# A different order of work in the opening and around the norm of each FFN, in a two-layer hybrid decoder trunk

### What is the reference?

```python
def rms_norm(x, g):
    y = x * lax.rsqrt(jnp.mean(x * x, axis=-1, keepdims=True) + EPS)
    return y * g

def swiglu(h, w_gate, w_up, w_down):
    return (jax.nn.silu(h @ w_gate) * (h @ w_up)) @ w_down

for i in range(2):
    x = x + 0.5 * swiglu(rms_norm(x, ffn1_norm[i]), ffn1_w_gate[i], ffn1_w_up[i], ffn1_w_down[i])
    h = rms_norm(x, mix_norm[i])
    z = h @ w_in[i]
    # three branches of z (windowed attention, gated MLP, pooling), each projected and gated, summed: merged
    x = x + merged @ w_out[i]
    x = x + 0.5 * swiglu(rms_norm(x, ffn2_norm[i]), ffn2_w_gate[i], ffn2_w_up[i], ffn2_w_down[i])
return rms_norm(x, final_norm)
```

### What does the change do?

The load of the first unit's four weight quarters is issued right behind the first of six small vector loads, instead of behind all six. In the first ScalarE sequence the copies of x out of PSUM (`keep(1)`) and the weight quarters stand later, behind the inputs. In each FFN the splitting of the third unit's weights stands ahead of the square root and the reciprocal, on both ScalarE and VectorE. The ones matmul stands behind 18 matmuls of the second unit, no longer behind 12.

```diff
--- before.py
+++ after.py
@@ -280,6 +280,13 @@
             counts = dict(split_made=Count())
 
 
+            def first_quarters():
+                counts["split_made"].next()
+                for q in range(D_PAIRS):
+                    a = slice(q * 2 * UNIT_N, (q + 1) * 2 * UNIT_N)
+                    sp.dma_start(raw[0][:, a].rearrange("p (k n) -> p k n", n=UNIT_N),
+                                 ffn1_w_gate[0].rearrange("(k p) n -> p k n", p=P)[:, 2 * q:2 * q + 2, 0:UNIT_N]).then_inc(first_loaded[q], 16)
+
             row = 0
             for vec in (ffn1_norm, final_norm, mix_norm, ffn2_norm, b_gate, c_scale):
                 if len(vec.shape) == 1:
@@ -290,6 +297,8 @@
                     src = vec.rearrange("l k p -> (l k) p")
                 sp.dma_start(vectors[row:row + src.shape[0], :], src).then_inc(gains_loaded if vec is ffn1_norm else vectors_loaded, 16)
                 row += src.shape[0]
+                if vec is ffn1_norm:
+                    first_quarters()
 
             def load(parts):
 
@@ -320,11 +329,6 @@
                         for k0, k1 in DOWN_K:
                             load([view(w_down, layer, half * (2 * UNIT_N) + d * UNIT_N, UNIT_N, k0, k1)])
 
-            sp.wait_ge(split_made, counts["split_made"].next())
-            for q in range(D_PAIRS):
-                a = slice(q * 2 * UNIT_N, (q + 1) * 2 * UNIT_N)
-                sp.dma_start(raw[0][:, a].rearrange("p (k n) -> p k n", n=UNIT_N),
-                             view(ffn1_w_gate, 0, 0, UNIT_N, 2 * q, 2 * q + 2)).then_inc(first_loaded[q], 16)
             load.slot = 1
 
             for layer in range(DEPTH):
@@ -445,7 +449,7 @@
                 for at, (c, k) in enumerate(order):
                     if c == 0 and need:
                         need(k)
-                    if at == 4 and pause:
+                    if at == 6 and pause:
                         pause()
                     a = slice(k * UNIT_N + c * P, k * UNIT_N + (c + 1) * P)
                     b = slice((x_k0 + k) * S, (x_k0 + k + 1) * S)
@@ -837,10 +841,10 @@
                     if not (first and not last):
                         split()
                     counts["unit"].next()
+                    split(k_next)
+                    counts["unit"].next()
                     if first:
                         root()
-                    split(k_next)
-                    counts["unit"].next()
 
                     act.wait_ge(evacuated[0], counts["ev0"].next())
                     nc.scalar.activation(gs[:, :], gs[:, :], ACT.Silu).then_inc(silu_made, 1)
@@ -906,13 +910,13 @@
             first_input(1, 0)
             first_input(1, 1)
             first_weights(1)
-            keep(1, side_evacuated[1])
-            first_weights(2)
             first_input(2, 0)
             first_input(2, 1)
-            first_weights(3)
+            first_weights(2)
             first_input(3, 0)
             first_input(3, 1)
+            first_weights(3)
+            keep(1, side_evacuated[1])
             keep(2, evacuated[1])
             slot[0] = 1
             split()
@@ -1235,10 +1239,14 @@
                     if not (first and not last):
                         split()
                     if first:
+
+                        split(k_next)
                         inverse_root(False)
                     done()
                     evac(0, scaled(two(gs[:, :]), 0))
-                    step(k_next)
+                    if not first:
+                        split(k_next)
+                    done()
                     v_ = evac(1, scaled(two(us[:, :]), 1))
 
                     dve.wait_ge(evacuated[1], v_)
```

### What does the profiler show before the change?

How to read it: one execution, slowest core, us unless ns; L and a number is a source line. 1 busy time by engine, 2 the same in 40 slices (tenths; PEclk the granted TensorE clock), 3 DMA queues, 4 the chain that set the end, 5 groups by cost and what they waited for, 6 DMA issues and landing times.

```text
span 2355.8 us, 26278 instructions
## 1 busy us (share of the span) xinstructions
PE 2337.0 (99%) x10990; PEld 1931.7 (82%) x10990; DVE 1078.0 (46%) x1030; ACT 703.1 (30%) x647; POOL 27.7 (1%) x58
## 2 busy tenths in 40 slices
PE   8999999999999999999999999999999999999998
PEld 6888888887888888888888888888878888888887
DVE  5444435555544554443344443365554455444433
ACT  4222222333522332222232222223344223222221
POOL 4000000000000000000000000000000000000000
PEclk9999999999999999999999999999999999999999
DMA  4233233332222323332333323332212232333231
GB/s 146 94 101 107 81 98 112 92 88 63 69 88 85 125 93 95 97 103 86 97 96 101 106 90 98 98 112 81 81 50 77 91 123 90 99 97 107 85 98 67
DMA packets 231324, 221.66 MB, mean 94 GB/s; under 512 B 4208, under 2 KB 229600, under 8 KB 231264
## 3 DMA queue, kind: packets, MB, share of 16 engines
q1 hardware_dynamic: 225744, 215.29, 29.0%
q10 hardware_dynamic: 5520, 5.51, 0.7%
HBM read 218.69 MB, written 2.10 MB: 94 GB/s over the span
## 4 chain that ended last, share of the span: by engine, by line
PE 97%; DVE 2%; ACT 1%; DMA 0%; issue 0%; SPq 0%; DVEq 0%; ACTq 0%
PE psum L453 83%; PE psum L660 6%; PE psum L594 2%; PE side L678 1%; PE side L707 1%; PE side L453 1%; PE psum L465 1%; DVE rstd L1230 1%; PE side L694 0%; PE side L689 0%; DVE w_lo L1130 0%; PE side L604 0%; PE side L576 0%; DMA raw<-in_ffn_w_gate_dram 0%; PE side L478 0%; PE side L615 0%
## 5 line engine op out<-in xcount | busy, mean ns | idle before, releaser
L453 PE MATMUL psum<-h_hi,w_hi 128*128 128x512 f32 x1968 | 769.4, 391 | 1.7 <-DVE w_lo L1130 1.4
L453 PE MATMUL psum<-h_hi,w_lo 128*128 128x512 f32 x1968 | 765.8, 389 | 0.0
L453 PE MATMUL psum<-h_lo,w_hi 128*128 128x512 f32 x1968 | 765.7, 389 | 0.0
L1130 DVE TENSOR_TENSOR w_lo<-raw,w_hi 128x2048 fp32r<-128x2048 f32 (+2 forms) x223 | 468.3, 2100 | 345.2 <-ACT w_hi L783 344.6
L783 ACT ACTIVATE w_hi<-raw 128x2048 fp32r<-128x2048 f32 (+2 forms) x223 | 391.9, 1757 | 611.3 <-PE psum L453 588.7
L453 PEld LDWEIGHTS psum<-h_hi,w_hi 128*128 128x128 f32 x1968 | 369.4, 188 | 80.9 <-DVE w_lo L1130 3.4
L453 PEld LDWEIGHTS psum<-h_lo,w_hi 128*128 128x128 f32 x1968 | 369.5, 188 | 77.5 <-issue 1.4
L453 PEld LDWEIGHTS psum<-h_hi,w_lo 128*128 128x128 f32 x1968 | 369.4, 188 | 77.1
L453 PE MATMUL psum<-act_hi,w_lo 128*128 128x512 f32 x704 | 273.9, 389 | 0.0
L453 PE MATMUL psum<-act_hi,w_hi 128*128 128x512 f32 x704 | 273.9, 389 | 0.0
L453 PE MATMUL psum<-act_lo,w_hi 128*128 128x512 f32 x704 | 273.9, 389 | 0.0
(11 more groups left out here) (209 smaller groups left out, 1883.7 us busy)
## 6 DMA issues: line engine op xcount, KB each, us to landing
raw<-in_ffn_w_up_dram SPq DMA_DIRECT2D x44, 1024.0 KB, 5.3
raw<-in_ffn_w_gate_dram SPq DMA_DIRECT2D x43, 1024.0 KB, 5.3
raw<-in_w_in_dram SPq DMA_DIRECT2D x42, 1024.0 KB, 5.3
raw<-in_ffn_w_down_dram SPq DMA_DIRECT2D x32, 1024.0 KB, 5.1
raw<-in_ffn_w_down_dram SPq DMA_DIRECT2D x16, 768.0 KB, 4.4
raw<-in_w_in_dram SPq DMA_DIRECT2D x24, 512.0 KB, 4.2
raw<-in_w_out_dram SPq DMA_DIRECT2D x8, 1024.0 KB, 5.1
raw<-in_w_proj_b_dram SPq DMA_DIRECT2D x8, 512.0 KB, 3.4
```

What stands on the lines that cost most here:

```text
L453: mm = nc.tensor.matmul(dst[:, c * S:(c + 1) * S], l[:, a], r[:, b], start=first and k == ks[0] and n == 0, stop=last and k == ks[-1] and ...
L1130: nc.vector.tensor_tensor(w_lo[s][:, a], raw[s][:, a], w_hi[s][:, a].bitcast(F32), ALU.subtract).then_inc(split_made, 1)
```

### How long did it take before?

| what | value |
|---|---|
| time, median of 3 runs | 2359.03 us (2358.94 to 2359.18) |
| the profiled execution: time, span of its trace | 2357.66 us, 2355.8 us |
| TensorE matmuls busy | 2337.0 us (99%) |
| VectorE, ScalarE busy | 1078.0 us (46%), 703.1 us (30%) |
| TensorE's waits for others, all four | 4.9 us (x), 2.7 us (first `w_lo`), 1.7 us (`acc`), 1.4 us (third unit's `w_lo`) |
| issue of the six vectors on SyncE's queue | starts at 0.82, 1.28, 1.69, 2.04, 2.53, 2.99 us |
| `norm_sums` of the last FFN: start; gs evicted; third unit's `w_lo` ready | 1996.89, 2003.95, 2006.15 us |
| `norm_sums` of the first FFN: start; gs evicted; third unit's `w_lo` ready | 30.66, 39.16, 41.36 us |

### What happened to the run time?

About level: a run takes 0.22% less time than it did.

| | before | after |
|---|---|---|
| time, median | 2358.61 us (2357.45 to 2359.27, 12 runs) | 2353.36 us (2352.75 to 2353.67, 12 runs) |
| ratio, 95% interval | | 0.9978 [0.9970, 0.9986] |
| the profiled execution: time, span | 2357.66 us, 2355.8 us | 2353.54 us, 2351.8 us |
| TensorE's waits in the opening | x 4.9, first `w_lo` 2.7, `acc` 1.7, third unit's `w_lo` 1.4 us | x 5.3, `acc` 1.0, second unit's `w_lo` 0.6, `gs` 0.3 us |

The kernel is 5.25 us (0.22%) faster. The two traces differ by 4.0 us of span. The profiled execution of before was 0.95 us faster than the median of its kernel, that of after 0.18 us slower, and this is the rest (2357.66 - 2353.54 = 4.12; 4.12 + 0.95 + 0.18 = 5.25).

What follows compares the result with a forecast made beforehand. TensorE was taken to bound the kernel, with idle time only in the first 45 us. 2.8 us from the sums to the third unit plus 0.4 for `acc` made 3.2 us less: 2355.9 us, range 2354.2 to 2358.2 us.

Steps and rivals of the forecast that it cites:

- the largest term: First norm, from the ones matmul (sums) to the third unit: 10.75 us before, 7.95 us forecast, 2.8 us less.
- nothing could be won behind the first 45 us: From 45 to 2340 us TensorE is busy 2294.75 of 2295 us, so no gain there; only the opening has idle time.
- the opening of one profiled execution stood for the kernel's: Opening: the forecast subtracted from one trace's times, such as a first product at 11.73 us, to start about 2 us earlier.
- The forecast of 7.95 us from the sums to the third unit: First norm: the wait for `w_lo` goes, and only 30 matmuls (6.8 us) follow the sums, hence 7.95 us.
- The Sqrt table load, forecast to leave the chain: First norm: the 1.21 us load should go ahead of the wait, as in the last FFN.
- no loss: Other FFNs: sums start 1.4 us later; eviction ends about 2005.3 us, still ahead of the third unit at 2006.1 us.
- The forecast's strongest way to the slow side: Early quarters delay x, and the 0.8 us margin at three other norms is missed by 1.5 us each: some 2362 us.
- That most of the early start is not kept: Opening: product starts about 2 us earlier, but copy (0.9) and quarter (0.6 us) on ScalarE's chain leave `acc` perhaps 0.4 us earlier.

### Why was the prediction wrong?

The forecast was 2355.9 us, 3.2 us less, with a range down to 2354.2; the kernel took 2353.36 us, 5.25 us less than before. The direction was right, and the largest term nearly so; the size was not. Two steps failed: that nothing could be won behind the first 45 us (1.2 us were), and that the opening of one profiled execution stood for the kernel's.

**The main cause of the measured gain** is that the third unit's weights are now split ahead of the norm's root. Before, VectorE made their low part (2.2 us) behind sums, root, reciprocal and eviction, and TensorE waited for it at all four FFN norms: 1.4 us at the first and about 0.4 us at each of the others. With the split moved alone the kernel took 2355.70 us against 2358.77 (3.1 us less); with the sums moved as well 2354.81 us (4.0 us less), most of the 5.25. In the two traces it is 3.7 of 3.97 us: 2.46 between the sums and the third unit of the first norm, and 1.2 at the others. The early weight loads are the second cause: alone they took 2355.90 us (2.9 us less), as much as the split alone within the noise, but together with the new ScalarE order they add only 1.3 us (4.0 to 5.25). Split, sums and loads together, without ScalarE's new opening order, took 6.5 us off, nearly the 6.8 us that the separate gains add to (3.96 and 2.87). The new order took 1.3 us of that back (1.32 in the traces, 1.25 in the medians), and so the whole change is 5.25 us faster.

**From the sums of the first norm to its third unit, predicted 2.8 us less: right in kind, and 0.3 us too much.** The traces give 10.75 us before and 38.66 - 30.37 = 8.29 us after, 2.46 us less, and `acc`, the squares that the sums wait for, 0.3 us earlier; together 2.75 us, where the forecast had 2.8 and 0.4. The forecast of 7.95 us from the sums to the third unit missed one thing: VectorE was still splitting (30.24 to 32.61 us) when the sums were done at 31.5 us, and so it read them about 1 us late. TensorE then waited 0.3 us for the eviction. The Sqrt table load, forecast to leave the chain, did so and made good for the rest. Before it ran at 32.59 us, behind the wait; after it ran ahead of the wait:

```profile
27.24 1.92 ACT L787 ACTIVATE w_hi<-raw 128x2048 fp32r<-128x2048 f32 x1
29.18 1.28 ACT L830 ACT_TABLE_LOAD   x1
33.25 0.63 ACT L830 ACTIVATE rstd<-rstd 128x512 f32<-128x512 f32 x1 [2.79 <-DVE rstd L1230]
```

The Trainium skill ("ScalarE: Activation LUTs", "What ACT_TABLE_LOAD costs") states about 1283 ns for the load itself; the 1.28 us of both traces agree.

**"Nothing can be won there", and for the other FFNs "no loss": the step that failed.** The forecast took TensorE for full behind the first 45 us. It asked only whether the eviction, at 2003.95 us before and about 2005.3 us after, would still come ahead of the third unit. It did not ask what the third unit waits for before the change, though the table had `w_lo` ready at 2006.15 us, and 2006.15 is later than 2005.96, where the next matmul was due at the pace of 0.227. Three norms had a wait of this kind, 0.39 us each, 1.2 us in all; it is gone after, and gone with the split moved alone (0.4 us won at each in its trace). The middle window hides it, as it shows 2294.75 us busy of 2295: a matmul counts 0.39 us as busy and the next follows after 0.227, so that a start put off by 0.24 us leaves 0.08 us of idle time. The Trainium skill says so in general ("Perfetto Trace Analysis", "Identifying the Most-Contended Engine"): the busy share of matmuls does not tell how close TensorE is to its limit, as they are pipelined. This trace agrees: 1.2 us were won where 0.25 us were idle.

The run that moved only the sums shows that there was no slack: it took 2363.74 us, 5.0 us more, and lost 1.36 us at each of these three norms, six matmuls' time. The forecast's strongest way to the slow side, that the eviction would miss a margin of 0.8 us there by 1.5 us each, had about the right size for the sums moved alone, but not the cause: in the last FFN the eviction ended at 2008.88 us, ahead of 2009.54, where the third unit was due, and the low weights behind it only at 2011.08. In the whole change the eviction there ended at 2001.70 us and the third unit started at 2002.36: a margin of 0.66 us was kept, and nothing stood behind the eviction any more.

**The opening was sized from one execution: the other step that failed.** The forecast subtracted from a trace whose first product started at 11.73 us and whose first twelve matmuls took 4.36 us up to the next step. Three other traces with the old place of the loads, the same instructions up to there, have it at 12.18 to 12.54 us, and 5.31 to 5.46 us for the twelve. That profiled execution was 0.95 us below its kernel's median, that of after 0.18 us above. With the loads early the start was 9.40 to 9.66 us in three traces, where the chain of waits begins with x and no longer with the weights. So the start came 2.3 us earlier than in the fast execution, and up to 3.1 us earlier than in the others. Matched in the two traces the whole change wins 3.97 us (2.75 at the first norm, 1.2 at the others); nearly all of the rest of the 5.25 us is these 0.95 and 0.18 us. With the missing 1.2 us the forecast would have been 2354.7 us, still inside its range and 1.3 us above what was measured. That the fast opening makes the 0.95 us is likely and not shown, as only one execution of before has a trace. The range should have been wider at its fast end for that.

**That most of the early start is not kept: right, and mostly the order's doing.** `acc` came 0.3 us earlier though the start came 2.3 us earlier. The forecast put this down to 1.5 us of copy and weight quarter that now stand on ScalarE's chain. With the old order restored the third unit started 1.32 us earlier, so that step is right. Another 0.6 us of the lead went in the first twelve matmuls, which took 4.97 us in the trace of after and 4.36 in that of before. Ahead of the third input ScalarE has to wait for TensorE's transposes in either kernel. Before, 4.0 us passed there (13.01 to 17.01 us), with the copy and a quarter in it:

```profile
14.62 1.03 ACT L901 ACTIVATE xT<-side 128x1024 f32<-128x1024 f32 x1 [1.62 <-DVE h_lo L1292]
15.54 0.62 ACT L896 ACTIVATE w_hi<-raw 128x512 fp32r<-128x512 f32 x1
17.01 1.27 ACT L890 ACTIVATE h_hi<-psum,table 128x512 fp32r<-128x512 f32 x2 [0.84 <-PE psum L523]
```

In the whole change 4.10 us pass there, all of them idle. So the early weights did not make this stretch longer; the new order emptied it.

The first twelve matmuls show also a spread that the change does not explain, as traces with the same place of the loads differ in it. Spaced by 0.43 us they run at the lower of TensorE's two levels (1.2 GHz), spaced by 0.23 us at the full 2.4 GHz. The granted clock (the last figure but two) shows it in the trace with the split moved alone, whose first product starts at 12.54 us with a spacing of 0.43 us:

```profile
8.00:11.00 3.00, 0.39 (x4) 0.15 (x2) 0.58 (x1) 0.20 (x1) 2.46 (x9) 1.00 1.10 353
12.00:18.00 6.00, 5.46 (x13) 4.23 (x14) 3.99 (x6) 3.22 (x6) 5.19 (x16) 0.50 0.48 153
19.00:25.00 6.00, 6.00 (x33) 5.06 (x31) 4.27 (x7) 5.96 (x8) 5.14 (x10) 1.00 0.00 2
```

In the trace of before the window from 12 to 14 us prints 1.00 although the matmuls there are spaced by 0.43 us, so for the other traces the spacing is the measure. In the profile of before seven started at the slow pace, with the early loads alone four, in the whole change ten (with and without the new ScalarE order), and in the three others with late loads all twelve:

```profile
14.00 0.63 PE L547 MATMUL psum<-h_hi,w_lo 128*128 128x512 f32 x1
14.43 0.53 PE L547 MATMUL psum<-h_hi,w_hi 128*128 128x512 f32 x1
14.80 0.39 PE L547 MATMUL psum<-h_lo,w_hi 128*128 128x512 f32 x1
15.03 0.39 PE L547 MATMUL psum<-h_hi,w_lo 128*128 128x512 f32 x1
```

That is before: the pace changes at 14.4 to 14.8 us, 2.7 us into the product. Each slow matmul costs 0.2 us. The Trainium skill ("TensorE: Matmul & The Clock Gate", "What's actually happening") says that the point of change differs from run to run, since the watch on TensorE's activity does not start with the kernel; the four, seven, ten and twelve agree with that, though they come from different kernels, one execution of each.

What stays open: whether the new ScalarE order costs as much with the late loads, and how often an execution of before has the fast opening; neither was run.

### What carries over to other kernels?

Before a step is called free of gain or loss, compare the end of every one of its inputs with its start, not only the one that the change touches; and judge the slack of a pipelined engine by the distance of starts, not by its busy time. Two moves can be worth more together than apart: the later sums alone cost 5.0 us, but behind the earlier split they gained 0.9 us more. Work that stands in an engine's wait for another engine costs nothing there; moved behind the wait it lay on the chain, and 1.5 us of it cost 1.3 us here. And a forecast of a few microseconds needs more than one trace of the kernel before, if its opening is a part of the sum.

### What did the runs show of the hardware?

The five later vector issues took 0.32 to 0.44 us each on the queue, and ahead of the weights they put their issue off from 1.28 to 3.36 us. When the weight quarters went ahead, x seems to have paid for it: in the three traces with early loads TensorE waited 0.6 us for x's second part, and in the four with late loads not at all. The full clock came after four to more than twelve matmuls of the same first product, though the kernels do the same up to there but for the place of the loads and the order on ScalarE; this alone spreads the opening by up to 1.6 us (eight matmuls of 0.2 us).

In two of the four traces with late loads (the split moved alone, and split and sums moved) the full clock had come once before and was lost again. With the split alone the granted clock is 1.00 from 8 to 11 us, TensorE has nothing to do between 8.4 and 12.54 us, where it waits for the first weights, and from 12 to 18 us the clock is 0.50. In the three traces with early loads, where the first product follows the transposes after at most 0.21 us, no such fall is seen.
